# DMA transposes from the first block on, reordered issue, and the norm's weights as one row spread by TensorE

**Trace summary.** How to read it: one execution, slowest core, us unless ns; L and a number is a source line. 1 busy time by engine, 2 the same in 40 slices (tenths; PEclk the granted TensorE clock), 3 DMA queues, 4 the chain that set the end, 5 groups by cost and what they waited for, 6 DMA issues and landing times.

```text
span 352.0 us, 6324 instructions; the slowest of 8 cores (350.2 to 352.0 us)
## 1 busy us (share of the span) xinstructions
PE 310.4 (88%) x1772; PEld 155.8 (44%) x1772; DVE 240.9 (68%) x410; ACT 214.8 (61%) x416; POOL 41.7 (12%) x94
## 2 busy tenths in 40 slices
PE   0399769998999999997999999997999998996992
PEld 0278434553444444543444444543444444542440
DVE  3435880888997474888987465888756568885455
ACT  3658746887686227869675237857664243696463
POOL 8331300001211010001220010000000121000000
PEclk9999999999999999999999999999999999999997
DMA  6999999998262845100253832000503143200114
GB/s 170 225 235 230 166 193 195 191 181 142 66 175 92 162 167 194 47 1 1 103 137 122 180 138 104 0 3 1 119 2 119 62 179 133 109 1 0 61 61 179
DMA packets 25233, 40.85 MB, mean 116 GB/s; under 512 B 16240, under 2 KB 16368, under 8 KB 24432
## 3 DMA queue, kind: packets, MB, share of 16 engines
q1 hardware_dynamic: 21312, 26.22, 24.1%
q0 software_dynamic: 3744, 14.22, 21.7%
q10 hardware_dynamic: 144, 0.02, 0.0%
HBM read 38.94 MB, written 8.39 MB: 134 GB/s over the span
## 4 chain that ended last, share of the span: by engine, by line
PE 62%; ACT 12%; issue 10%; DVE 10%; DMA 3%; DVEq 1%; POOL 1%; ACTq 0%; POOLq 0%
PE ps L326 35%; PE ps L434 14%; PE ps L347 6%; DMA on<-x 3%; PE ps L305 3%; DVE bb L882 2%; ACT sx L676 1%; DVE yb L976 1%; ACT Rbf L661 1%; ACT sa L716 1%; ACT sa L556 1%; ACT em L647 1%; ACT L716 1%; ACT rso L680 1%; DVE kinv L904 1%
## 5 line engine op out<-in xcount | busy, mean ns | idle before, releaser
L326 PE MATMUL ps<-hT,wg 128*128 128x512 bf16 x640 | 145.8, 379 | 3.9 <-ACT sa L716 3.8
L326 PEld LDWEIGHTS ps<-hT,wg 128*128 128x128 bf16 x640 | 61.3, 98 | 74.1 <-issue 5.9
L434 PE MATMUL ps<-wout,mixT 128*128 128x512 bf16 x256 | 56.5, 379 | 1.6 <-DVE mixT L1004 1.6
L326 PE MATMUL ps<-hT,wp 128*128 128x512 bf16 x224 | 51.3, 379 | 1.4 <-DVE yb L987 1.4
L434 PEld LDWEIGHTS ps<-wout,mixT 128*128 128x128 bf16 x256 | 25.0, 98 | 32.5 <-issue 3.4
L326 PEld LDWEIGHTS ps<-hT,wp 128*128 128x128 bf16 x224 | 21.3, 97 | 25.5 <-issue 1.9
L716 ACT ACTIVATE sa<-ps 128x512 f32<-128x512 f32 x32 | 18.7, 597 | 17.4 <-PE ps L326 13.9
L347 PE MATMUL ps<-wp,hT 128*128 128x512 bf16 x96 | 22.7, 379 | 0.0
L918 DVE CAST_PREDICATED scm<-cb_sb,sx 128x512 bf16<-128x512 uint16 x16 | 10.9, 685 | 15.7 <-PE sx L371 15.7
L1014 DVE TENSOR_TENSOR on<-ps,on 128x512 f32<-128x512 f32 x16 | 11.1, 691 | 14.9 <-PE ps L434 14.9
L617 ACT ACTIVATE tt<-ps 128x512 f32<-128x512 f32 x16 | 9.6, 599 | 18.7 <-PE ps L326 13.1
(11 more groups left out here) (140 smaller groups left out, 472.6 us busy)
## 6 DMA issues: line engine op xcount, KB each, us to landing
wg<-w_g POOLq DMA_DIRECT2D x5, 1024.0 KB, 41.8
xa<-x SPq DMA_DIRECT2D x9, 512.0 KB, 4.9
bb<-x SPq DMA_DIRECT2D x8, 512.0 KB, 4.2
on<-x SPq DMA_DIRECT2D x8, 512.0 KB, 4.3
out<-on SPq DMA_DIRECT2D x8, 512.0 KB, 2.7
out<-bb SPq DMA_DIRECT2D x7, 512.0 KB, 2.9
wp<-w_p POOLq DMA_DIRECT2D x12, 256.0 KB, 19.0
wout<-w_out POOLq DMA_DIRECT2D x1, 2048.0 KB, 67.8
```

Source lines behind the costliest of these rows:

```text
L326: ins = pe.matmul(bank[:], w, hT[j % 2][:, k, :], start=(k == 0), stop=(k == 7))
L434: ins = pe.matmul(bank[:], mixT[:, k, i * 128:(i + 1) * 128], wout[:, k, hf * 512:(hf + 1) * 512], start=(n == 0), stop=(n == 7))
```

**Old kernel.**

- time, median of 3 runs: 353.69 us (353.58 to 355.38)
- profiled execution: time / span of its slowest core: 353.54 / 352.0 us
- TensorE busy: 310.4 us, 88%
- VectorE busy: 240.9 us, 68%
- ScalarE busy: 214.8 us, 61%
- TensorE's share of the chain that ended last: 62%
- DMA: 40.85 MB, mean 116 GB/s

**Computes.**

```python
h = rmsnorm(x, norm_gain)
q, f_logit, v, z_a, u, gate_b, gate_c, z_b = split(h @ w_in)   # 8 groups of 512 columns
f = lb + (1 - lb) * sigmoid(f_logit); k = 1 - f                # gated linear recurrence, 4 heads of 128
o_a = grouped_rmsnorm(hgrn2_chunkwise(q, log(f), k, v), hgrn_gain, 4) * silu(z_a)
y = gate_b * causal_depthwise_conv(gate_c * u, conv_w)         # width 3
o_b = grouped_rmsnorm(y, conv_gain, 8) * silu(z_b)
out = rmsnorm(x + concat(o_a, o_b) @ w_out, final_gain)
```

**Change tried.** The norm's weights `ng` come as one row of 1024 float32 values in two transfers on ScalarE's queue; two float32 products with a row of ones spread them over the partitions, and ScalarE and VectorE copy one half each into `gbc`. Tiles 4 to 7 and block 0's inverse keys are transposed by DMA. In the first block only the first forget product is still done in halves. `first_outproj` does seven of eight steps of both halves of a block's first output tile before it waits for the last mixed piece. The order of several operations on ScalarE and VectorE changes: `square_x` and `normalise` of a block's fourth tile move behind the gates, `square_y(j, 0)` moves ahead of `rstd_o(j, 1)` and `exps(j + 1, 3)`, and `square_x(4)` moves ahead of the first tanh.

```diff
-    ng_d = nc.dram_tensor("ng", [128, D], F32, kind="ExternalInput").ap()
+    ng_d = nc.dram_tensor("ng", [1, D], F32, kind="ExternalInput").ap()
...
         def xn_home(t):
-            return xn[t % 2][:] if t < 8 or t % 4 < 2 else em[t % 2][:].bitcast(BF16)
+            if t < 4 or t % 4 < 2:
+                return xn[t % 2][:]
+            return ((rso, rsc) if t < 8 else em)[t % 2][:].bitcast(BF16)
...
             load_x(0)
-            sp.dma_start(out=gbc[:], in_=ng_d).then_inc(d_gbc, 16)
-            sp.wait_ge(d_w[GU], 16)
+            for t in range(4, 8):
+                transpose_x(t)
+            for h in range(4):
+                transpose_k(0, h)
             sp.dma_start(out=fgbc[:], in_=fg_d).then_inc(d_fgbc, 16)
...
             def update(j, i):
...
-                    pe.wait_ge(a_v, 4 * j + 2)
-                if i == 0 and j == 0:
-                    pe.wait_ge(v_v, 2)
-                if j == 0:
-                    pe.wait_ge(a_kt, i + 1)
-                elif i == 0:
+                    pe.wait_ge(a_v, 4 * j + 4)
                     for h in range(4):
-                        pe.wait_ge(d_kt[h], 16 * j)
+                        pe.wait_ge(d_kt[h], 16 * j + 16)
...
+            def first_outproj(j):
+                order = z_order(j)
+                halves = []
+                for hf in range(2):
+                    bank, prev = ps.put(("out", 4 * j, hf))
...
+                    for n in range(7):
+                        if hf == 0:
+                            pe.wait_ge(v_mix, 8 * j + n + 1)
+                        pe.matmul(bank[:], mixT[:, order[n], 0:128], wout[:, order[n], hf * 512:(hf + 1) * 512],
+                                  start=(n == 0), stop=False)
+                    halves.append(bank)
+                pe.wait_ge(v_mix, 8 * j + 8)
+                for hf in range(2):
+                    pe.matmul(halves[hf][:], mixT[:, order[7], 0:128], wout[:, order[7], hf * 512:(hf + 1) * 512],
+                              start=False, stop=True).then_inc(ps.full, 1)
...
+            pe.wait_ge(d_gbc, 32)
+            pe.wait_ge(v_one, 1)
+            for hf in range(2):
+                bank, _ = ps.put(("g", 0, hf))
+                pe.matmul(bank[:], Tst[0][0:1, 0:128], (rso, rsc)[hf][0:1, :], start=True,
+                          stop=True).then_inc(ps.full, 1)
             pe.wait_ge(d_cb, 16)
-            for t in range(4):
+            for t in range(3):
                 transposes(t)
+            first_forget(0)
+            transposes(3)
+            first_forget(1)
+            for h in range(1, 4):
+                inproj(0, GF, h)
             for h in range(4):
-                forget_half(h, 0)
-                forget_half(h, 1)
-            first_values(0)
-            transposes(4)
...
+                first_values(h)
+            for h in range(4):
+                inproj(0, GQ, h)
             for j in range(NB - 1):
                 for i in range(4):
-                    if j == 0:
-                        k_tokens(j, i)
                     inproj(j + 1, GF, i)
...
             act.activation(out=pd[:, 24:25], in_=epsb[:], func=AF.Tanh).then_inc(a_tab, 1)
+            square_x(4)
             tanh_f(0, 0)
...
                 square_o(j, 1)
+                square_y(j, 0)
+                rstd_o(j, 1)
                 exps(j + 1, 3)
-                rstd_o(j, 1)
-                square_y(j, 0)
...
-                if j + 2 < NB:
-                    square_x(4 * j + 11)
                 rstd_c(j, 3)
                 for k in z_order(j):
                     silu(j, k)
+                if j + 2 < NB:
+                    square_x(4 * j + 11)
...
             normalise(4)
-            first_v(0)
+            normalise(5)
             scan(0, 0)
-            first_v(1)
-            normalise(5)
             scan(0, 1)
-            copy_hT(5)
             normalise(6)
-            scan(0, 2)
             k_inverse(0, 0)
             q_decayed(0, 0)
             normalise(7)
-            scan(0, 3)
+            scan(0, 2)
             k_inverse(0, 1)
             q_decayed(0, 1)
-            copy_hT(7)
...
-                if j + 2 < NB:
-                    normalise(4 * j + 11)
                 for k in z_order(j):
                     mix(j, k)
                 residual(4 * j)
+                if j + 2 < NB:
+                    normalise(4 * j + 11)
```

More of the change, by code:

```diff
@@ L146, in build_nc @@
             sem("a_tanh"), sem("a_v"), sem("a_ln"), sem("a_en"), sem("a_dec"), sem("a_ep"))
-        a_kt, a_R, a_u, a_z, a_ssq2 = sem("a_kt"), sem("a_R"), sem("a_u"), sem("a_z"), sem("a_ssq2")
+        a_g, v_g, v_one = sem("a_g"), sem("v_g"), sem("v_one")
+        a_R, a_u, a_z, a_ssq2 = sem("a_R"), sem("a_u"), sem("a_z"), sem("a_ssq2")
         a_osq, a_oln, a_ors = sem("a_osq"), sem("a_oln"), sem("a_ors")
@@ L157, in build_nc @@
         v_mix, v_add, v_fin = sem("v_mix"), sem("v_add"), sem("v_fin")
-        v_v = sem("v_v")
         p_halo = sem("p_halo")
@@ L193, in hT_ready @@
         def hT_ready(t):
-            if t < 8:
-                return (v_hT if t % 2 else a_hT), t // 2 + 1
-            return d_hT[t % 4], 16 * (t // 4 - 1)
+            if t < 4:
+                return ((v_hT, 1), (v_hT, 2), (a_hT, 1), (v_hT, 3))[t]
+            return d_hT[t % 4], 16 * (t // 4)
         def read(key):
@@ L202, in read @@
             n = 4 * j + i + 1
+            if kind == "g":
+                return (a_g, v_g)[i], 1
             if kind == "u":
@@ L210, in read @@
                 return hT_ready(4 * j + i)
[L211 to L214, removed]
+            return {GF: a_tanh, GV: a_v, GQ: v_q, GU: a_u, GGC: v_cu, GGB: v_y, "sc": v_scm, "o": v_on,
+                    "so": a_ors, "sc2": a_crs}[kind], n
         def sp_program(sp):
@@ L242, in transpose_x @@
                 sp.wait_ge(v_xn, t + 1)
-                if t % 4 == 0:
+                if t >= 8 and t % 4 == 0:
                     sp.wait_ge(ps.full, ps.get((GZB, t // 4 - 2, 3))[1])
@@ L249, in transpose_k @@
             def transpose_k(j, h):
-                if h == 0:
+                if j and h == 0:
                     sp.wait_ge(sx.full, sx.get(("u", j - 1, 3))[1])
@@ L291, in transposes, with first_forget @@
                 ins.then_inc(ring.full, 1)
-            def forget_half(sub, hf):
+            def first_forget(hf):
                 if hf == 0:
-                    bank, prev = ps.put((GF, 0, sub))
-                    pe.wait_ge(d_wp[sub], 16)
-                else:
[L299 to L302, removed]
+                    bank, prev = ps.put((GF, 0, 0))
+                    pe.wait_ge(d_wp[0], 16)
+                else:
+                    bank, _ = ps.get((GF, 0, 0))
+                for t in (2 * hf, 2 * hf + 1):
+                    pe.wait_ge(*hT_ready(t))
                 ts = slice(hf * 256, hf * 256 + 256)
                 for k in range(8):
-                    ins = pe.matmul(bank[:, ts], wp[:, sub, k, :], hT[0][:, k, ts],
-                                    start=(k == 0), stop=(k == 7))
+                    ins = pe.matmul(bank[:, ts], wp[:, 0, k, :], hT[0][:, k, ts], start=(k == 0), stop=(k == 7))
                 if hf:
@@ L313, in inproj @@
                     pe.wait_ge(*read(prev))
-                if j == 0 and g == GQ:
-                    pe.wait_ge(d_wp[8 + sub], 16)
+                if j == 0 and g in (GF, GQ):
+                    pe.wait_ge(d_wp[4 * WP.index(g) + sub], 16)
                 elif j == 0 and sub == 0:
@@ L318, in inproj @@
                 if g == GF and sub == 0:
-                    for t in range(4 * j + (2 if j == 1 else 0), 4 * j + 4):
+                    for t in range(4 * j, 4 * j + 4):
                         pe.wait_ge(*hT_ready(t))
@@ L350, in v_tile @@
                 ins.then_inc(ps.full, 1)
[L352 to L361, removed]
             def scores(j, i):
@@ L428, in outproj @@
                     pe.wait_ge(*read(prev))
-                if j == 0 and i == 0 and hf == 0:
-                    pe.wait_ge(d_wo, 16)
                 for n, k in enumerate(z_order(j)):
-                    if i == 0 and hf == 0:
-                        pe.wait_ge(v_mix, 8 * j + n + 1)
                     ins = pe.matmul(bank[:], mixT[:, k, i * 128:(i + 1) * 128],
@@ L436, in outproj @@
                 ins.then_inc(ps.full, 1)
+            def first_outproj(j):
[3 more added lines that the diff above has]
+                    bank, prev = ps.put(("out", 4 * j, hf))
+                    if prev:
+                        pe.wait_ge(*read(prev))
+                    if j == 0 and hf == 0:
+                        pe.wait_ge(d_wo, 16)
+                    for n in range(7):
[14 more added lines that the diff above has]
+                          stop=True).then_inc(ps.full, 1)
             pe.wait_ge(d_cb, 16)
-            for t in range(4):
+            for t in range(3):
                 transposes(t)
-            for h in range(4):
```

(79 more changed lines are left out.)

**Effect.** The edit cost 11.8% of the run time.

| | before | after |
|---|---|---|
| time, median | 353.89 us (4 runs) | 395.43 us (4 runs, 394.07 to 398.47) |
| ratio, 95% interval | | 1.1176 (1.1102 to 1.125) |
| span of the slowest core in the profile | 352.0 us | 396.1 us |

A forecast was written before the change was run, and what follows sets the result against it. TensorE was taken to bound the kernel from about 20 us on, so getting through block 0's start counts. The terms 2 + 2 + 1.5 + 0.8 gave about 6 us less, 347.5 us, range 342.5 to 353 us.

The forecast's parts named there:

- The transposes leave TensorE, and the products wait for tile 7 instead of the keys: Block 0's start: transposes of tiles 4 to 7 and keys leave TensorE; block 1's forget products wait for tile 7's DMA transpose.
- Tile 7's transpose takes about 8 us: Block 0's start: DMA transpose after normalisation near 41 us, taken as 8 us, between 3.2 us alone and 12.8 us amid weights.
- The products start near 49 us: Block 1's forget products on TensorE start near 49 us instead of about 51.4 us, 2 us earlier.
- The way in which it might end slower: Block 0's start: four transposes queue amid weights, tile 7 lands at 57 us, block 1 starts 6 us late; 355.5 us; slower 0.10.
- Another 2 us since the products run through without key transposes: Block 1's forget products on TensorE: 32 of about 0.22 us need 7 us, where 8.8 us passed before; 2 us less.
- the 4 us forecast: Gain at block 1's start: 2 us from products starting earlier and 2 us from their running through without key transposes.
- The norm's row: Kernel start: one row takes 512 KB out of the first DMA traffic, but its copy precedes ScalarE's first square; nothing counted.
- the earlier `square_y`: Steady blocks: moved ahead of an exponential, it can take perhaps 1.5 us of 3.9 us waiting.
- the split output product: Steady blocks: splitting the first output product hides about half of a 1.6 us wait, counted as 0.8 us.

**Why the prediction was wrong.**

Forecast were 347.5 us, some 6 us less than before; measured were 395.4 us, some 42 us more. The main cause of the 42 us is that block 1's first products now wait for the DMA transpose of token tile 7, and that this transpose, issued into the weight stream, landed only when the stream ended. TensorE waited 47.3 us at that one place, from 51.4 to 98.7 us. With the loads of the gate and output weights held back until the transposes had landed the changed kernel took 357.5 us instead of 395.4, and the transpose of tile 7 was issued at 40.2 us and landed 3.3 us later, instead of an issue at 93.5 us behind two others of 28 and 37 us. With tile 7 alone given to DMA in the kernel before, that kernel took 392.6 us.

- **The transposes leave TensorE, and the products wait for tile 7 instead of the keys.** Right as a mechanism. Tile 7 was normalised by 39.7 us, where about 41 us was estimated.
- **Tile 7's transpose takes about 8 us.** This is the step that failed: the transpose landed 58.8 us after the normalisation, and 42.4 us after its issue where it was the only one. It was put between the 3.2 us of a transpose with the queues free and the 12.8 us of a 512 KB load issued amid the stream, as if time went with bytes. It goes with packets: in the kernel with tile 7 alone on DMA, 142 transpose packets of 256 B started in 6 us beside 130 weight packets, nearly all of them of 8 KB, that took 0.74 us each. The 512 KB load in rows of 4 KB was 128 packets, 8 for each of 16 engines if spread evenly; a tile of half the bytes is 1,024, 64 for each. With the same bytes sent as ordinary copies of 128 packets a tile, the wait for tile 7 was 13.0 us instead of 47.3. The kernel before had the pace on record: its 512 KB load was not the only one amid the stream, two more behind it landed at 66.5 and 75.4 us, some 8 to 9 us apart, so about 1 us for a packet of each engine. By packets one tile would take some 64 to 70 us (an estimate), longer than the stream still ran, so a landing at the stream's end, near 88 us, was to be expected.
- **The products start near 49 us.** Tile 7 at 49 us would not have been enough for it: TensorE came to these products only at 51.4 us, since on this core it had waited 7.3 us for block 0's query weights. Before, it did not wait for them on any core; with the transposes replaced by ordinary copies, or with the later weights held back, it waited 1.7 us at most. The prediction put nothing for what the transposes would take from the stream.
- **The way in which it might end slower: four tiles queue, tile 7 lands 16 us after its normalisation, 355.5 us.** The right direction and the wrong size for the same reason: it landed 59 us after, 54 of them before its issue began. Four tiles were not needed either; one alone cost 39 us.
- **Another 2 us since the products run through without key transposes.** Not to be seen in the changed kernel, where the products restarted at the lower granted clock: 32 of them took 8.79 us, against the 32 x 0.22 = 7.0 us that the prediction reckoned with. With the stream held back the scores started 9.4 us earlier than before, at 50.5 us. So the start gained more than the 4 us forecast, but it was bought there with 13.4 us of waiting for gate weights.
- **The norm's row: nothing; the earlier `square_y`: 1.5 us; the split output product: 0.8 us.** Too low, at 2.3 us together. All of the change but the transposes and the order of the start that goes with them took 348.4 us, 5.5 us (1.6%) less than the kernel before: the start came 1.5 us earlier, where the row is all that differs, the waits for the squares (3.9 us) and for the last mixed piece (1.6 us) went entirely, and 1.6 us came back as longer waits for the convolution's `yb`. The changed kernel won 3.1 us after its late start; the same two waits are gone there.

What was not tried: transposes issued only when the stream has ended with the order of the start otherwise kept, or the stream in smaller packets. Open is why, with several transposes waiting, the query weights came late and the 256 B packets took 0.23 to 0.45 us each from 74 us on instead of 0.03. On the slowest core the last weights landed at 96 us, on the other seven at 87 to 93 us, against 88 to 90 us before, so a slower end of the stream is not the rule; TensorE waited 43 to 47 us for tile 7 on every core.

**What to carry to other kernels.**

Before a transfer is moved into a stretch in which the DMA engines are full, count its packets for each engine and multiply by the time of one packet of each queue. In this case that estimate gives 64 x (0.74 + 0.03) = 49 us for a transposed tile (42.4 us measured, the last part as the stream ran out) and 8 x (0.69 + 0.10) = 6.3 us for an ordinary copy of the same bytes, whose packets took about 7 us. The transposed tile had eight times the packets of the copy. Look also at what ordinary loads on the same queue take to land in that stretch: 20.3 and 28.7 us for 512 KB said here that a transfer behind them would not be quick. A bundle of edits is best costed one by one, since here 5.5 us of gain and a wait of 47 us came in one change.

**What the runs showed of the hardware that had not been expected.**

- One packet for one: with both queues full, 256 B, 2 KB and 4 KB packets each got about as many starts as the stream's (142 to 130, 120 to 123, 100 to 95 in 6 us). A 256 KB transpose that lands in 3.2 us with the queues free took 42.4 us, some 6 GB/s. With several transposes waiting this held only up to about 74 us.
- With earlier transposes of its queue still under way, the issue of one DMA transpose took 28.4 and 37.3 us, against 1.2 to 1.3 us in the later blocks, and all that stood behind it on the queue was late. The first one in the stream took 1.5 us to issue, the lone one 1.6 us.
- With the transposes in it the stream was late as well: TensorE waited 2.4 to 7.3 us for query weights on the eight cores, and 1.7 us at most where ordinary copies moved the same bytes.
- Idle for 47 us, TensorE restarted at the granted clock of 0.5, and its first 32 products took 1.8 us longer than the 7.0 us of 32 x 0.22 us.
